# Which repeated rows are left out, how far the u rows run ahead, and the order of ScalarE's work in an expert stage

## What was changed

PLAIN goes from 3 to 2, so that column 2 of v also leaves repeated rows out (and pushes its weights on, one more comparison, count and push). LEAD goes from 10 to 12. A weight's three parts take five operations on ScalarE in place of six, with fewer waits between them; on ScalarE the count of a column now stands ahead of the weight of column e+2, where it stood behind that of e+2 and ahead of e+3's. Up to column 15, `pick_sum` stands ahead of `row_or_none` on VectorE.

```diff
--- before.py
+++ after.py
@@ -67,8 +67,8 @@
 SMALL = SH + 3 * HEADS
 QUARTERS, QUARTER = 4, 512
 SHARED = EXPERTS
-PLAIN = 3
-LEAD = 10
+PLAIN = 2
+LEAD = 12
 EQUALS = 4
 PICKS = 16
 PARTS = 3
@@ -223,7 +223,7 @@
         own_x = sb("own_x", COLS)
         pick = g0_row
         id_f, id_low, weight = sb("id_f", EXPERTS), sb("id_low", EXPERTS), sb("weight", EXPERTS)
-        rest, count = sb("rest", 2 * EXPERTS), sb("count", EXPERTS)
+        rest, count = sb("rest", EXPERTS), sb("count", EXPERTS)
         v_rows = sb("v_rows", EXPERTS, I32)
         parts = sb("parts", PARTS * EXPERTS, BF16)
         shares = sb("shares", 4 * PARTS * OWN, BF16)
@@ -841,9 +841,8 @@
             turn_keys(1)
             spread_ids(1)
             add_rows(0)
+            push(PLAIN)
             add_rows(1)
-            push(PLAIN)
-            add_rows(2)
             push(PLAIN + 1)
             push(PLAIN + 2)
             for e in range(PLAIN, EXPERTS - 1):
@@ -1154,14 +1153,14 @@
             def weight_parts(e):
 
                 part = lambda n: parts[:, e * PARTS + n:e * PARTS + n + 1]
-                left = [weight[:, e:e + 1], rest[:, 2 * e:2 * e + 1], rest[:, 2 * e + 1:2 * e + 2]]
+                whole, left = weight[:, e:e + 1], rest[:, e:e + 1]
                 act.wait_ge(ev("acted"), e + 1)
                 act.wait_ge(ev("gates_kept"), e // TOPK + 1)
-                st(act.activation(left[0], act_row[:, e:e + 1], ACT.Copy, scale=choice_gate[:, e:e + 1]))
-                for n in range(PARTS - 1):
-                    st(copy(part(n), left[n]))
-                    st(act.activation(left[n + 1], part(n), ACT.Identity, bias=left[n], scale=-1.0))
-                copy(part(PARTS - 1), left[PARTS - 1]).then_inc(ev("parts_ready"), 1)
+                st.mark(act.activation(whole, act_row[:, e:e + 1], ACT.Copy, scale=choice_gate[:, e:e + 1]))
+                st(act.activation(part(0), act_row[:, e:e + 1], ACT.Copy, scale=choice_gate[:, e:e + 1]))
+                st.mark(act.activation(left, part(0), ACT.Identity, bias=whole, scale=-1.0))
+                st(act.activation(part(1), part(0), ACT.Identity, bias=whole, scale=-1.0))
+                act.activation(part(2), part(1), ACT.Identity, bias=left, scale=-1.0).then_inc(ev("parts_ready"), 1)
 
             def count_equal(e):
 
@@ -1175,16 +1174,16 @@
                 if PLAIN <= e < SHARED:
                     weight_parts(e)
 
-            for e in range(PLAIN):
+            for e in range(4):
                 weigh(e)
             keep_keys(1)
             keep_ids(1)
-            for e in range(PLAIN, PLAIN + 3):
+            for e in range(4, PLAIN + 2):
                 weigh(e)
             for e in range(PLAIN, SHARED):
                 count_equal(e)
-                if e + 3 < EXPERTS:
-                    weigh(e + 3)
+                if e + 2 < EXPERTS:
+                    weigh(e + 2)
                 if e == TOPK - 5:
                     act.wait_ge(ev("choice_in"), 2)
                     act.activation(choice_gate[:, TOPK:2 * TOPK], choice_gate[:, TOPK:2 * TOPK], ACT.Exp)\
@@ -1733,18 +1732,19 @@
             pick_own(1)
             best_pairs()
             u_dot(3)
-            pick_own(2)
             experts_of(1)
             u_dot(4)
             low_ids(1)
             u_dot(5)
             for e in range(PLAIN, SHARED):
                 compare(e)
-                if e + 3 < EXPERTS:
+                if PLAIN < e < EXPERTS - 3:
                     u_dot(e + 3)
                 share_out(e)
+                if PLAIN + 4 <= e < TOPK:
+                    pick_sum(e - 4)
                 row_or_none(e)
-                if e >= PLAIN + 4:
+                if e >= TOPK:
                     pick_sum(e - 4)
                 if e == TOPK - 4:
                     gates_of(1)
```

## What the kernel has to compute

```python
def peer_ffn(h, w_q, sub_keys, u, v):          # h: 256 tokens x 2048
    ...                                         # 8 heads, 16 experts of each: experts, best_s
    gate = jax.nn.softmax(best_s, axis=-1)
    ...
    ue = u[eb]                                  # rows of 2048 f32, of 16384 experts
    act = gelu(einsum('btd,bthkd->bthk', hb, ue))
    return einsum('bthk,bthkd->btd', (gb * act), v[eb])
```

## Where the time went without the edit

| | |
|---|---|
| time, median of 3 | 788.15 us (786.9 to 789.19) |
| the profiled execution's own time / its span | 785.84 us / 784.1 us (slowest core; the others from 778.5 us) |
| busy: TensorE, VectorE, ScalarE, GpSimd | 75%, 47%, 35%, 12% |
| DMA, whole span | 257.65 MB, 329 GB/s |
| DMA share in 20 us stretches from 620 to 720 us | 1.00, 0.97, 1.00, 1.00, 0.99 |
| busy of ScalarE, 640 to 660 us; 700 to 720 us | 19.14 us; 9.88 us |
| a weight's parts on ScalarE | 3 operations of 294 or 295 ns and 3 copies of 206 ns |
| first rows of v chosen by the comparison (column 3) | 623.90 us |

### Profiler output for the unedited kernel

One profiled execution on the slowest core, in us unless ns is written; L12 is line 12 of the kernel. 1 busy time (PEld: TensorE's weight loads), 2 busy tenths in 40 slices (PEclk: granted clock), 3 DMA queues, 4 the chain that ended last, 5 costly groups with the idle time before them and its releaser, 6 DMA issues.

```text
span 784.1 us, 11608 instructions; the slowest of 8 cores (778.5 to 784.1 us)
## 1 busy us (share of the span) xinstructions
PE 589.2 (75%) x4860; PEld 381.3 (49%) x4860; DVE 367.2 (47%) x664; ACT 272.5 (35%) x478; POOL 93.5 (12%) x84
## 2 busy tenths in 40 slices
PE   4799999999899999999887755656652265554465
PEld 3687877766568877877762200002221143332122
DVE  4834581535446664744441100002146778765652
ACT  4523231341425634322331100000211699864441
POOL 1200000000000000000000000000042358234322
PEclk9899999999999999999997755555665568665556
DMA  8999999999999999999999999999999999999996
GB/s 273 330 339 332 337 340 334 340 339 334 341 341 334 339 338 339 333 341 339 338 337 334 338 339 337 336 336 338 332 312 325 336 317 314 330 333 337 334 319 178
DMA packets 36691, 257.65 MB, mean 329 GB/s; under 512 B 4648, under 2 KB 4652, under 8 KB 5848
## 3 DMA queue, kind: packets, MB, share of 16 engines
q1 hardware_dynamic: 26784, 191.77, 72.4%
q0 software_dynamic: 9664, 64.60, 25.1%
q10 hardware_dynamic: 192, 0.55, 0.3%
HBM read 260.25 MB, written 0.26 MB: 332 GB/s over the span
## 4 chain that ended last, share of the span: by engine, by line
DMA 43%; PE 41%; DVE 6%; ACT 5%; issue 3%; POOL 1%; POOLq 0%; SPq 0%; DVEq 0%
PE bank L403 21%; DMA ring_sb<-peer_v,v_rows_sb 9%; PE bank L444 8%; DMA ring_sb<-w_wo 7%; DMA ring_sb<-w_wqb 4%; DMA ring_sb<-w_bn 3%; DMA ring_sb<-w_wqa 3%; DMA ring_sb<-w_wink 3%; DMA ring_sb<-w_bs 3%; DMA ring_sb<-w_v 3%; DMA ring_sb<-w_b 3%; DMA ring_sb<-w_x 2%; ACT kT_sb L1170 2%; PE bank L420 2%; PE bank L837 2%
## 5 line engine op out<-in xcount | busy, mean ns | idle before, releaser
L1252 DVE TENSOR_TENSOR ring_lo_sb<-ring_sb,w_hi_sb 128x2048 fp32r<-128x2048 f32 x44 | 100.8, 2290 | 171.1 <-ACT w_hi_sb L939 170.9
L939 ACT ACTIVATE w_hi_sb<-ring_sb 128x2048 fp32r<-128x2048 f32 x44 | 84.1, 1912 | 198.0 <-DMA ring_sb<-w_x 82.0
L444 PE MATMUL bank<-ring_sb,late_sb 128*32 128x512 f32 (+1 forms) x512 | 83.7, 781 | 51.0 <-DMA ring_sb<-w_bs 16.3
L837 PE MATMUL bank<-ring_sb,g_row_sb 128*32 128x256 f32 x464 | 50.9, 583 | 69.0 <-DMA ring_sb<-peer_v,v_rows_sb 46.4
L403 PEld LDWEIGHTS bank<-h_hi_sb,w_hi_sb 128*128 128x128 f32 x576 | 70.9, 190 | 38.0 <-issue 34.1
L403 PE MATMUL bank<-h_hi_sb,w_hi_sb 128*128 128x256 f32 x576 | 78.1, 288 | 9.8 <-ACT w_hi_sb L939 9.2
L403 PE MATMUL bank<-h_lo_sb,w_hi_sb 128*128 128x256 f32 x576 | 75.0, 283 | 0.0
L403 PE MATMUL bank<-h_hi_sb,ring_lo_sb 128*128 128x256 f32 x576 | 74.9, 283 | 0.0
L403 PEld LDWEIGHTS bank<-h_lo_sb,w_hi_sb 128*128 128x128 f32 x576 | 71.7, 192 | 0.0
L403 PEld LDWEIGHTS bank<-h_hi_sb,ring_lo_sb 128*128 128x128 f32 x576 | 71.7, 192 | 0.0
L444 PEld LDWEIGHTS bank<-ring_sb,late_sb 128*32 128x32 f32 x512 | 16.2, 144 | 113.8 <-DMA ring_sb<-w_wo 41.1
(11 more groups left out here) (294 smaller groups left out, 650.5 us busy)
## 6 DMA issues: line engine op xcount, KB each, us to landing
ring_sb<-w_mg SPq DMA_DIRECT2D x32, 1024.0 KB, 17.2
ring_sb<-w_q SPq DMA_DIRECT2D x16, 1024.0 KB, 14.6
ring_sb<-w_z SPq DMA_DIRECT2D x16, 1024.0 KB, 19.4
ring_sb<-w_x SPq DMA_DIRECT2D x16, 1024.0 KB, 16.6
ring_sb<-w_bn SPq DMA_DIRECT2D x16, 1024.0 KB, 22.1
ring_sb<-w_bs SPq DMA_DIRECT2D x16, 1024.0 KB, 25.9
ring_sb<-w_wo SPq DMA_DIRECT2D x16, 1024.0 KB, 26.2
ring_sb<-w_v SPq DMA_DIRECT2D x8, 1024.0 KB, 23.7
```

What stands on the lines that cost most here:

```text
L444: mm = pe.matmul(b[j * OWN:(j + 1) * OWN, 0:cols], lhs(kt), w[:, at:at + cols], start=(kt == 0), stop=(kt == KT - 1 and kind not in bias_r ...
L837: mm = pe.matmul(bank[h][j * OWN:(j + 1) * OWN, 0:S].rearrange("p (q c) -> p q c", q=2), pick_ap(e), by_block[:, h, j], start=False, stop= ...
L939: return act.activation(out, x, ACT.Copy)
L1252: v.tensor_tensor(lo_ap(n), slot_ap(n), hi_of(m).bitcast(F32), ALU.subtract).then_inc(lo_ready, 1)
```

## Expected

The prediction took the expert stage to be bound by DMA, its engines 97 to 100% busy. Saved bytes and lost queue time summed as 788.15 - 0.5 + 3.5 = about 791 us, range 786.3 to 795.5 us.

## Timing with the edit

Run time went up by 2.8%.

| | before | after |
|---|---|---|
| time, median of 6 runs each | 788.25 us | 810.02 us |
| ratio, 95% interval | | 1.028 (1.0248 to 1.0311) |
| the profiled execution's own time / its span | 785.84 / 784.1 us | 811.28 / 809.3 us |

The changed kernel is 2.8% slower, about 22 us; 791.0 us was predicted, with 786.3 to 795.5 us as the range. It reached its last projection 4.8 us later in this execution than in the one of before (595.52 against 590.75 us), ahead of anything that the change touches; the other 22 us of its span come after.

A forecast was written before the change was run, and what follows sets the result against it.

The forecast's parts named there:

- This mechanism: Gathers from 33 on, 9 rooms: a dot frees the gather four places on instead of eight, so the queue runs nearly dry.
- the loop from a v tile's landing: Expert stage, v tile's landing through sums, push, compare and dot to the next issue: 7.9 us (679.56 to 687.47).
- 4.2 us are left between issue and landing: Gathers 34 to 56: 4 x 3.02 - 7.9 = 4.2 us; 0 to 0.6 us lost in each of about 12 pairs, 3.5 us.
- the early stretch: Around 640 us, where the rate sinks to 299 GB/s: a smoother start, claimed only within the 786.5 us alternative.
- the way to the other side: Whole kernel: issue-to-landing time suffices or loop shortens, engines stay full: 786.5 us; faster by over 0.3% had chance 0.17.
- leaving repeated rows out of column 2 too: Gathers of v column 2: an estimated 17% of its rows left out, saving 0.18 MB or 0.5 us.
- the five operations for a weight's parts and the earlier count: ScalarE, full only up to about 680 us: cheaper weight parts and earlier first count free no time at the end by themselves.

## Review

### Why the prediction had the right direction and the wrong size

**The cause of the loss.** The change made the kernel 2.8% slower (810.02 against 788.25 us) because gathering 12 u tiles ahead of v in place of 10 lets the DMA queue run empty: a room comes free only when its u tile is dotted, and that dot now comes only four gathers ahead of the gather that takes the room, where it came eight ahead. With that one constant changed in the kernel before the ratio was 1.029; the changed kernel with its u tiles dotted two columns earlier, so that rooms come free eight gathers ahead again, stood at 1.000. This mechanism was predicted, and it is right. What it costs was not.

**Step: the loop from a v tile's landing, through its sums, the hand-over of weights, the comparison and the dot, to the next issue takes 7.9 us.** Right. On the changed kernel's chain it is again 7.9 us (the sums start at 723.76 us, the next gather is issued at 731.61 us).

**Step: 4.2 us are left between issue and landing, about what a gather needs, so 0 to 0.6 us are lost in a pair of gathers and 3.5 us in all.** This step failed: the time that a gather needs was put too low. The prediction took 3.0 us of transfer and a fixed time of 1.2 us, the latter from a store of 256 KB on another queue that took 2.0 us; these two make the very 4.2 us that are left, so the 0.3 us a pair did not come out of the sum but was an allowance. The traces show 6.5 to 7.2 us from issue to landing with a queue run dry; GpSimd needs 1 us to issue, and the engines, idle from 739 us, are full 3 us after the issue's start at 738.73 us. The loop is then 7.9 + 6.6 = 14.5 us for four gathers instead of 12.1: 1.2 us a pair, four times the 0.3 us assumed. Between gathers 34 and 52 that made 11.1 us (64.9 against 53.8 us). With 11 rooms kept up to gather 52, which widens the distance to six gathers, the ratio fell from 1.028 to 1.013. The Trainium skill, "DMA: Bandwidth & Descriptors", section "Anatomy of one DMA — SWDGE (gpsimd) path", puts the fixed part of such a transfer at about 2.0 us and the rate at 436 GB/s; an estimate by it for 1 MB is 2.0 + 2.4 = 4.4 us. The 6.6 us measured here are above that. How they divide into issue, start, what was left of the gather ahead and the gather's own transfer was not separated by a run.

**Step: the early stretch, if anything, gets smoother.** This stood only in the way to the other side, where it was worth some 1.2 us of gain with no working; the sum had no term for the early stretch at all. It was a loss: a term was missing. Where 11 rooms are in use, the gathers now wait one by one for the dot of a column, and a column takes over 4 us because of ScalarE's count of up to 3.4 us. Gathers 20, 21 and 22 were issued at 644.32, 648.83 and 653.25 us, where before they came at 637.66, 639.51 and 642.66 us (4.8 us of each difference lie ahead of the stage), and the DMA share from 640 to 660 us was 0.65 instead of 0.98 on the slowest core. By the landings on that core about 7.6 us are this, and 3.0 us more were lost behind gather 52. The two together agree with the 1.3%, some 10 to 11 us, that stayed when only the stretch between was mended by more rooms; no run separated them.

**Step: leaving repeated rows out of column 2 too saves 0.18 MB or 0.5 us.** The bytes are about right (0.22 MB on core 3, 64.64 to 64.42 MB; 0.16 to 0.29 MB on the eight cores). No run shows the time: the changed kernel with its u tiles dotted two columns earlier stands at 0.9997 (0.998 to 1.0015), which holds both 0 and 0.5 us.

**Step: the five operations for a weight's parts and the earlier count free no time at the end.** Right: alone in the kernel before they gave 0.9991 (0.9965 to 1.0016). One thing was not seen: with 10 u tiles ahead the rest of the change costs 0.4% (0.2 to 0.6%). There the row numbers of column 2 are wanted at gather 14, and GpSimd stood 18.1 us before it; with 12 tiles ahead it is gather 16 that wants them. That this wait is the cause was not shown.

### What to carry to other kernels

In a ring of rooms with two kinds of tenants, count for each kind how many transfers lie between the event that frees a room and the transfer that takes it, multiply by the time of one, and subtract the engines' loop; what is left must cover issue, start, transfer and completion of one transfer with room to spare. Here 10 us were enough and the 4 us that the sum left were not, and one more tile ahead, 12 in place of 11, made all the difference (ratios 1.001 and 1.029), so a change of the prefetch distance goes together with the place of the consumer. Take the bare issue-to-landing time from the same kind of DMA at the same size, not from a smaller one on another queue.

### What the runs showed of the hardware

A gather of 128 rows of 8 KB, issued by GpSimd into a queue that is about to run dry, took 6.5 to 7.2 us from the start of its issue to its use, though in a full queue one gather passes every 3.0 us. So the time between gathers in a full queue says little of what a single one needs.

The rate around a hole is uneven. In single microseconds of the changed kernel with a DMA share of 0.98 or more it was 115 GB/s from 733 us, in the hole of 732 to 735 us, 360 GB/s right behind the hole of 739 to 742 us and 418 to 426 GB/s just ahead of the holes. Over whole stretches of 20 us from 680 to 760 us, GB/s divided by the DMA share gives 311 to 363, against 330 to 338 in the kernel before: a stream with holes makes up little of what it lost in them.
